# Residual adds moved to VectorE in the output stage, feed-forward tiles normed inside it, down weights loaded in parts, and layer 1's output weights loaded during the recurrence

### What is the reference?

```python
for layer in range(2):
    g = norm_gains[layer]
    h = rmsnorm(x, g[0])
    y = gdn_mla_mixer(h, ...) if layer == 0 else rglru_mixer(h, ...)   # ends in "@ w_out"
    x = x + rmsnorm(y, g[1])
    h = rmsnorm(x, g[2])
    x = x + rmsnorm(memory_cross_attention(h, mem_n, wq, wkv, wo), g[3])
    h = rmsnorm(x, g[4])
    x = x + rmsnorm(swiglu(h, w_in, w_out), g[5])

def swiglu(h, w_in, w_out):
    gate, up = jnp.split(h @ w_in, 2, axis=-1)
    return (jax.nn.silu(gate) * up) @ w_out
```

### What was edited?

It has five parts.

1. In the output stage both adds to `x_sb` are issued on VectorE, right behind the instruction that writes `tm` or `ty` (events cxm and cxy). `tm` and `ty` have one buffer each instead of two. In layer 0 VectorE waits for the residual's load (xin) where GpSimd did.
2. The first eight feed-forward tiles are normed inside the output stage, tile t in steps t+10 and t+11: ScalarE's three-instruction chain on tile t at the end of step t+10 (`frs`), VectorE's `hb` at the end of step t+11, SyncE's transpose as the last of step t+11. They go through one buffer. Gain 0 is loaded in step 2 and scaled in step 10; gain 1 is loaded in step 16 and scaled at the start of the feed-forward.
3. The down weights are loaded in eleven parts, one behind each group's loads in the first half, three behind the last.
4. In layer 1 the output stage's gains and `wout` are loaded once the last input product of the recurrence is done (`lX`, 7, 1); GpSimd issues wout's loads ahead of unit 6's products. `fA` and `fVW` are still loaded after the last product.
5. TensorE's first eight output products of layer 1 wait for unit 6's products instead of unit 7's; ScalarE and VectorE wait for unit 7's at the start of the stage.

Some buffers have moved so that these don't overlap, and the slab is 864 bytes larger.

```diff
 def ffn_pool(k, l, f):
...
-    pool.wait_ge("x", prev, 15)
-    for q in range(2):
-        pool.dma(f["wout"][:, q * 11:(q + 1) * 11, :], w_out[:, q * 11:(q + 1) * 11, :]).then_inc(
-            k.landed("wout%d" % q, ("ffn", l)), 16)
     for half in range(2):
         for g in range(0 if half else 2, 11):
             ffn_load(k, l, f, half, g)
+            if half == 0:
+                for q in ((g - 2,) if g < 10 else (8, 9, 10)):
+                    pool.dma(f["wout"][:, 2 * q:2 * q + 2, :], w_out[:, 2 * q:2 * q + 2, :]).then_inc(
+                        k.landed("wout0", ("ffn", l), q), 16)
...
 def ffn_h(k, l, f, t):
     dve = k.dve
-    dve.wait_ge("ssd", ("ffn", l), t // 8 * 8 + 7)
-    dve.wait_ge("rs", ("ffn", l), t // 8)
-    if t >= 2:
-        dve.wait_ge("fhT%d" % (t % 2), l, t - 2)
+    dve.wait_ge("frs", l, min(t, 8))
+    if t >= 8:
+        dve.wait_ge("ssd", ("ffn", l), 15)
+    if t >= 1 and t != 9:
+        dve.wait_ge("fhT%d" % ffn_buf(t), l, ffn_back(t))
...
 def ca_sp(k, l, f, free):
     sp = k.sp
     if free is not None:
         sp.wait_ge(*free)
-        ca_gains(k, l, f)
         ca_scores_load(k, l, f)
         ca_values_load(k, l, f)
...
+def ca_pool(k, l, f):
+    k.pool.wait_ge("cO", l, 15)
+    ffn_load(k, l, k.ff, 0, 0)
+    ffn_load(k, l, k.ff, 0, 1)
...
 def ca_dve(k, l, f, mev):
...
             dve.wait_ge("cms", l, s)
-            if s >= 2:
-                dve.wait_ge("x", tag, s - 2)
-            dve.stt(f["tm"][s % 2][:, :], k.bank(0, 2), f["rsm"][:, s:s + 1], f["gm"][:, :], ALU.mult,
+            if s >= 1:
+                dve.wait_ge("cxm", l, s - 1)
+            dve.stt(f["tm"][:, :], k.bank(0, 2), f["rsm"][:, s:s + 1], f["gm"][:, :], ALU.mult,
                     ALU.mult).then_inc(k.up("cmt", l, s))
+            if l == 0:
+                dve.wait_ge("xin%d" % (s // 2))
+            dve.wait_ge("cmt", l, s)
+            dve.tt(k.x[:, s, :], k.x[:, s, :], f["tm"][:, :], ALU.add).then_inc(k.up("cxm", l, s))
...
 def rglru(k, prev):
     f = lru_map(k)
+    k.ca = ca_map(k, f["mix_top"])
...
-    return mix_out_xattn(k, 1, LT, f["mT"], ca_map(k, f["mix_top"]), w_o, ("lm", 7, 1),
-                         lambda i: [("lm", 7, 1)])
+    mix_out_xattn(k, 1, f["mT"], k.ca, ("lm", 7, 1),
+                  lambda i: [("lconv", 7, 1), ("lm", 6 if i < 8 else 7, 1), ("lti", 7, 1)])
```

More of the change, by code:

```diff
@@ L419, in ffn_pool, with ffn_gain, ffn_buf, ffn_back @@
             ffn_load(k, l, f, half, g)
+            if half == 0:
+                for q in ((g - 2,) if g < 10 else (8, 9, 10)):
+                    pool.dma(f["wout"][:, 2 * q:2 * q + 2, :], w_out[:, 2 * q:2 * q + 2, :]).then_inc(
+                        k.landed("wout0", ("ffn", l), q), 16)
         for i in range(half * 8, half * 8 + 8):
             post_pool(k, ("ffn", l), i)
-def ffn_gains(k, l, f):
-    for i in range(2):
-        gain_load(k, f["gains"][i], ("ffn", l, i), k.dram["norm_gains"][l, 4 + i, :])
+def ffn_gain(k, l, f, i):
+    gain_load(k, f["gains"][i], ("ffn", l, i), k.dram["norm_gains"][l, 4 + i, :])
+def ffn_buf(t):
+    return 0 if t < 8 else t % 2
+def ffn_back(t):
+    return t - 1 if t <= 8 else t - 2
 def ffn_turn(k, l, f, i):
     sp = k.sp
+    b = ffn_buf(i)
     sp.wait_ge("h", ("ffn", l), i)
[L433 to L436, removed]
+    if i >= 1 and i != 9:
+        sp.wait_ge("fhT%d" % b, l, ffn_back(i))
+    sp.dma_t(f["hT"][:, :, (i % 8) * 128:(i % 8 + 1) * 128], f["hb"][b][:, :]).then_inc(
+        k.landed("fhT%d" % b, l, i), 16)
 def ffn_sp(k, l, f):
@@ L442, in ffn_sp, with ffn_norm_act @@
         ffn_turn(k, l, f, i)
-def ffn_sq_act(k, l, f, prev, half):
+def ffn_norm_act(k, l, f):
     act = k.act
-    for t in range(half * 8, half * 8 + 8, 2):
-        act.wait_ge("x", prev, t)
-        if t >= 2:
+    for t in range(8, 16, 2):
+        act.wait_ge("cxy", l, t)
+        if t >= 10:
             act.wait_ge("ssa", ("ffn", l), t - 2)
@@ L495, in ffn_pe @@
     for half in range(2):
-        for i in (6, 7):
-            pe.wait_ge("fhT%d" % (i % 2), l, half * 8 + i)
+        if half == 0:
+            pe.wait_ge("fhT0", l, 7)
+        else:
+            pe.wait_ge("fhT0", l, 14)
+            pe.wait_ge("fhT1", l, 15)
         n = 0
@@ L783, in ca_map @@
     f["PT"] = [m("PT%d" % i, [8, 128], BF16) for i in range(2)]
-    f["tm"] = [m("tm%d" % i, [D], F32) for i in range(2)]
-    f["ty"] = [m("ty%d" % i, [D], F32) for i in range(2)]
+    f["tm"] = m("tm", [D], F32)
+    f["ty"] = m("ty", [D], F32)
     f["junk"] = m("junk", [D], BF16)
@@ L790, in ca_map @@
         f[n] = [m(n + "%d" % i, [4], F32) for i in range(2)]
+    f["end"] = m.top
     return f
@@ L820, in ca_sp @@
         sp.wait_ge(*free)
-        ca_gains(k, l, f)
         ca_scores_load(k, l, f)
         ca_values_load(k, l, f)
-    for s in range(1, 18):
+    for s in range(1, 19):
         i = s - 1
@@ L837, in ca_sp @@
                 k.landed("cPT%d" % (i % 2), l, i), 16)
+        if s == 2:
+            ffn_gain(k, l, k.ff, 0)
         if s == 16:
             sp.wait_ge("cO", l, 15)
[L840 to L851, removed]
[L852 to L865 removed]
+            ffn_gain(k, l, k.ff, 1)
+        if s >= 11:
+            ffn_turn(k, l, k.ff, s - 11)
+def ca_pool(k, l, f):
+    k.pool.wait_ge("cO", l, 15)
+    ffn_load(k, l, k.ff, 0, 0)
+    ffn_load(k, l, k.ff, 0, 1)
 def ca_pe(k, l, f, mT, mev):
@@ L986, in ca_dve, with mix_out_xattn @@
             dve.wait_ge("cys", l, i)
[L987 to L989 removed]
+            if i >= 1:
+                dve.wait_ge("cxy", l, i - 1)
+            dve.stt(f["ty"][:, :], k.bank(4, 2), f["rsy"][:, i:i + 1], f["gy"][:, :], ALU.mult,
                     ALU.mult).then_inc(k.up("cyt", l, i))
[L991 to L1006 removed]
+            dve.wait_ge("cyt", l, i)
+            dve.tt(k.x[:, i, :], k.x[:, i, :], f["ty"][:, :], ALU.add).then_inc(k.up("cxy", l, i))
+        if s == 10:
+            gain_scale(k, k.ff["gains"][0], ("ffn", l, 0))
+        t = s - 11
+        if 0 <= t < 8:
+            ffn_h(k, l, k.ff, t)
+def mix_out_xattn(k, l, mT, f, free, mev):
+    k.ff = ffn_map(k, l, f["end"])
     ca_sp(k, l, f, free)
[L1008 removed]
+    ca_pool(k, l, f)
     ca_pe(k, l, f, mT, mev)
[L1010 to L1011 removed]
+    ca_act(k, l, f, mev)
+    ca_dve(k, l, f, mev)
     return ("xa", l)
```

155 lines of the change are left out of this document (61 added, 94 removed).

### What does the profiler show before the change?

One profiled execution on the slowest core, in us unless ns is written; L12 is line 12 of the kernel. 1 busy time (PEld: TensorE's weight loads), 2 busy tenths in 40 slices (PEclk: granted clock), 3 DMA queues, 4 the chain that ended last, 5 costly groups with the idle time before them and its releaser, 6 DMA issues.

```text
span 2995.9 us, 31890 instructions; the slowest of 8 cores (2971.7 to 2995.9 us)
## 1 busy us (share of the span) xinstructions
PE 2093.6 (70%) x10909; PEld 1000.4 (33%) x10909; DVE 1235.4 (41%) x1714; ACT 990.3 (33%) x1940; POOL 483.0 (16%) x334
## 2 busy tenths in 40 slices
PE   1777566663555458855998998765419845997998
PEld 0322233332444333322443443322103312443443
DVE  3666544433444436761231111447726761221211
ACT  1564233432333334431121111556625531121111
POOL 0000000000222213330112103002113330112102
PEclk9998778875667569977999999787659977998999
DMA  8111289874122352257523630301042256624631
GB/s 151 43 45 31 46 142 166 149 144 112 32 49 50 61 191 53 43 88 115 71 43 49 79 43 14 44 7 15 0 109 41 43 98 105 78 39 96 84 43 57
DMA packets 410859, 214.64 MB, mean 72 GB/s; under 512 B 268998, under 2 KB 390024, under 8 KB 409548
## 3 DMA queue, kind: packets, MB, share of 16 engines
q0 software_dynamic: 130976, 90.20, 21.5%
q1 hardware_dynamic: 279724, 122.40, 18.4%
HBM read 219.99 MB, written 16.96 MB: 79 GB/s over the span
## 4 chain that ended last, share of the span: by engine, by line
PE 48%; DVE 17%; DMA 12%; ACT 8%; issue 8%; SPq 6%; POOL 1%; DVEq 0%; ACTq 0%; POOLq 0%
PE ps L100 48%; SPq L169 5%; DVE xc L136 4%; DMA hT<-hb 2%; ACT junk L116 2%; ACT P L116 2%; DVE hb L136 2%; DVE mx L147 1%; DVE tm L136 1%; DVE nb L131 1%; DMA W<-xa_wkv 1%; DMA Td<-Y 1%; DVE A L153 1%; DMA wout<-o_w_out 1%; DMA PT<-P 1%
## 5 line engine op out<-in xcount | busy, mean ns | idle before, releaser
L100 PE MATMUL ps<-hT,wg 128*128 128x512 bf16 x1408 | 339.1, 384 | 122.4 <-DMA hT<-hb 92.3
L127 DVE TENSOR_TENSOR actT<-tmp,ps 128x512 bf16<-128x512 f32 x176 | 121.1, 688 | 558.3 <-PE ps L100 519.6
L100 PE MATMUL ps<-hT,wu 128*128 128x512 bf16 x1408 | 334.1, 380 | 0.0
L100 PE MATMUL ps<-wout,actT 128*128 128x512 bf16 x1408 | 304.5, 379 | 4.0 <-DVE actT L127 4.0
L116 ACT ACTIVATE tmp<-ps 128x512 f32<-128x512 f32 x176 | 105.1, 597 | 487.8 <-PE ps L100 487.7
L100 PEld LDWEIGHTS ps<-hT,wg 128*128 128x128 bf16 x1408 | 138.8, 99 | 293.2 <-issue 130.9
L116 ACT ACTIVATE junk<-ps 128x1024 bf16<-128x1024 f32 x96 | 98.1, 1022 | 339.7 <-PE ps L100 339.7
L100 PEld LDWEIGHTS ps<-wout,actT 128*128 128x128 bf16 x1408 | 137.5, 98 | 171.0 <-issue 5.8
L100 PEld LDWEIGHTS ps<-hT,wu 128*128 128x128 bf16 x1408 | 138.4, 98 | 168.3 <-issue 3.8
L100 PE MATMUL ps<-fVW,PT 128*128 128x512 bf16 x512 | 121.1, 392 | 51.1 <-DMA PT<-P 51.1
L100 PE MATMUL ps<-fA,xhT 128*128 128x512 bf16 x512 | 120.7, 391 | 37.0 <-ACT P L116 33.4
(11 more groups left out here) (277 smaller groups left out, 3352.2 us busy)
## 6 DMA issues: line engine op xcount, KB each, us to landing
wg<-ffn_w_in POOLq DMA_DIRECT2D x44, 512.0 KB, 6.1
wu<-ffn_w_in POOLq DMA_DIRECT2D x44, 512.0 KB, 7.9
wout<-ffn_w_out POOLq DMA_DIRECT2D x4, 2816.0 KB, 29.3
xs<-x SPq DMA_DIRECT2D x16, 512.0 KB, 4.8
W<-xa_wkv POOLq DMA_DIRECT2D x8, 1024.0 KB, 13.0
x_sb<-x SPq DMA_DIRECT2D x8, 1024.0 KB, 17.3
y<-x_sb SPq DMA_DIRECT2D x4, 2048.0 KB, 8.2
W<-xa_wq POOLq DMA_DIRECT2D x4, 1024.0 KB, 12.0
```

What stands on the lines that cost most here:

```text
L100: ins = self.h.matmul(out, a, b, start=(start and i == 0), stop=(stop and i == n - 1))
L127: return self.h.tensor_tensor(out=out, in0=in0, in1=in1, op=op)
```

### What were the times without the change?

| | us |
|---|---|
| median of 3 runs | 3002.18 (2996.91 to 3011.71) |
| the profiled execution, slowest core | 2996.93 |
| its span (first to last instruction) | 2995.9 |
| PE busy / DVE / ACT / POOL, share of the span | 70% / 41% / 33% / 16% |
| chain that ended last: PE / DVE / DMA / ACT | 48% / 17% / 12% / 8% |
| PE waiting for `hT<-hb` transposes, whole run | 92.3 |
| PE waiting for `wout<-o_w_out`, whole run | 52.0 |

### Faster or slower?

The kernel now needs 4.0% less time.

| | before | after |
|---|---|---|
| median of 3 runs, us | 3002.18 | 2882.08 (2879.85 to 2883.05) |
| ratio, with 95% interval | | 0.9596 [0.9570, 0.9622] |
| profiled execution / its span, slowest core, us | 2996.93 / 2995.9 (core 3) | 2879.85 / 2878.8 (core 1) |

What follows compares the result with a forecast made beforehand. VectorE's 12.48 us output-stage steps, with hb and nb stalled by GpSimd adds, set the pace; TensorE waits after them. Gains 52.7 + 47.5 + 36.3 = 136.5 us took 2996.93 to 2860, plus 5.3 to 2865; range 2848 to 2900.

Steps and rivals of the forecast that it cites:

- Adds on VectorE: Output stage: moving GpSimd's two adds to VectorE ends the stalls of hb and nb; a step falls from 12.48 to 11.60 us.
- second rival: Output stage: the stalls are not GpSimd's and stay, 87 us, total near 2952 us; chance 0.04.
- One feed-forward tile a step: Output stage from step 11: one more VectorE operation of 1.20 us, steps of 12.80; first ri to last 173.4 us.
- The tail: From the output stage's last ri to the first feed-forward product: 17.7 to 20.5 us, taken as 20.5.
- third rival: Output stage: TensorE's clock falls to its lower level, steps of 19.4 us, total near 3081 us; chance 0.03.
- The loads beside the transposes: Late output stage: first feed-forward weight loads may delay a transpose of P, 2.9 us at most, taken as 1.
- first rival: Late output stage: loads outlast 15.8 us, last three steps' transposes of P late, up to 9 us a layer, near 2883; chance 0.10.
- Entry of layer 1: Start of layer 1's output stage: early wout load gains 37.8 us, less 1.5 for late fA and fVW: 36.3 us.
- three terms: Gains of 52.7 us in layer 0's output stage, 47.5 in layer 1's and 36.3 at layer 1's entry.
- Down weights in parts: First feed-forward half: eleven part loads fit beside the groups' loads with 2 us of cover a group; cost nothing.
- fourth rival: First feed-forward half: the parts of the down weights fall behind, 16 us a layer, total near 2897 us; chance 0.05.

Runs made afterwards that it cites:

- adds_on_gpsimd: The changed kernel with both residual adds of the output stage back on GpSimd: median 2894.56 us, ratio 0.9627 to the kernel before.
- loads_last: The changed kernel with the first two feed-forward weight loads after the last transpose of P, the other two after the eighth tile's: 2864.40 us, ratio 0.9531 to before.
- norm_after_stage: The changed kernel with the eight feed-forward tiles squared, normed and transposed after the output stage again: ratio 0.9743 to the kernel before.
- late_output_weights: The changed kernel with layer 1's wout loaded after the last recurrent product again, gains still early: ratio 0.9707 to the kernel before.
- split_loads: The changed kernel with two feed-forward weight loads after tile 12's transpose of P, two after the eighth feed-forward tile: ratio 0.9571 to the kernel before.

### Why was the prediction right, and what it mis-sized?

**Adds on VectorE: right.** 11.60 us was forecast, 11.52 measured, with hb at 1.28 and nb at 0.17 us; adds_on_gpsimd brings both stalls back. The second rival (2952) is out.

**One feed-forward tile a step: right.** 12.80 forecast, 12.65 to 13.14 measured. First ri to last: 173.4 us forecast, and 173.5 and 173.0 measured where no load lies in the stage (loads_last). The tail was 20.5 forecast, 19.6 and 19.3 measured; its last product was slow again (6.39 us), as taken. The granted clock was 0.99 from 1150 to 1300 us, and 1.00 in the later steps alone (1241 to 1291 us), where TensorE was busy for 42.11 of 50 us. So the third rival (3081) is out.

**The loads beside the transposes: the step that failed.** The prediction allowed "2.9 us at most, with 1.3 us of the loads left by then; I take 1". It took 7.56 us as the longest transpose, let only the one of tile 13, near the loads' end, be held, and priced the product behind it at 3.61 us. What TensorE waited for was tile 12's, 2 us behind the loads' start: it took 10.08 us. TensorE, idle for 8.31 us, then worked at a granted 0.59, which added 2.42 (6.03 - 3.61). The slack in the step took up part of this; 5.7 us came through (15.90 against 10.2 where no load lies there). The stage took 179.6 and 179.5 us: 6 a layer over the 173.4, where 1 was allowed. This is close to the first rival, which had a chance of 0.10: the loads did last longer than 15.8 us (18.7), but one late product made the loss, not three transposes 2.9 us late each, and it came to two thirds of that rival's 9 us. With the tails 1 us shorter, feed-forward started 199.2 and 198.8 us after the first ri instead of 194.9: 8.2 us in both layers.

**Entry of layer 1: right.** 36.3 us forecast; the time from the last recurrent product to the first ri is 28.8, against 66.2 - 36.3 = 29.9. The 1.5 us allowed for late `fVW` weren't needed: it landed in 12.3 us instead of 23.3.

**The time before, mis-sized by its core.** All three terms took the slowest core of one execution as the time before: 247.6, 242.4 and 66.2 us. The medians of the eight cores are 244.1, 240.8 and 62.9, together 8.4 us less to gain. Sum: 136.5 - 8.2 - 8.4 + 1.1 (entry) = 121.0 us, which is the gain by the table. That the time came out at the first rival's 2883 is therefore partly luck: half of what was missing came from this term.

**Down weights in parts: right that they cost nothing, incomplete on what they give.** The products take 154.08 us and wait for no part, so the fourth rival (2897) is out. The cover was thinner than the 2 us forecast, though: a part landed 11.6 us (median) after its issue, which on core 1 comes 1.73 us behind the group's first load, so 13.3 of some 13.8 us a group. But "cost nothing" hides that the parts are needed: with two loads at the old place the last hT takes 17.76 us, 30 us in all. In the forecast this gain stands unseen inside the tail, where hT's transpose was put at 3.1 us without a word on what had left its way. The prediction put the rest of the long stretch before down to the eight tiles that are normed only then. The chain of the kernel before, between the second and the third row, shows that two hT transposes beside the down weights were most of it, and that 7.56 us was not the longest transpose on record:

```profile
1345.12 19.12 DMA hT<-hb
...
1365.75 18.31 DMA hT<-hb
```

Undone one at a time, the parts are worth by the table's columns 17.4 us (adds), 42.6 (norm inside the stage), 29.0 (down weights in parts) and 30.8 (early weights): 119.8 in sum, against 121.0 for the whole change. So close a match is partly luck, since in adds_on_gpsimd and norm_after_stage the loads also held other transposes. By whole times they come to 17, 47, 30 and 39; there the first column's differences and the spread of the cores are in it. Part 5 and the early gains were undone in no run. late_output_weights keeps both, and its entry takes 59.6 us against 62.9 before, so some 3 us may be theirs; that is not shown.

### What carries over to other kernels?

A DMA on which an engine waits, such as a transpose in every step of a pipeline, has to be checked against every bulk load that goes out near it: look up when the load is issued, find the first transposes behind that moment, and price each at its worst. Loads with slack go behind the last such transpose; here two waits and no other change gave 13.6 us more (2878.03 to 2864.40). And take "time before" from the median of the cores, with the slowest core as its bound.

### What did the runs show of the hardware?

- A transposing DMA of SyncE's queue that goes out shortly behind the four 512 KB loads of GpSimd's queue takes 10.08, 10.03, 10.24 (norm_after_stage) or 11.06 us (adds_on_gpsimd) instead of some 3. Two such loads were enough for 9.9 us (split_loads). Beside the two down-weight loads it was 17.76 us, and 19.12 and 18.31 in the kernel before. The Trainium skill, page "DMA: Bandwidth & Descriptors", section "Queues, rings and completion order", says that each DMA engine takes turns between its queues packet by packet; a transpose that takes longer beside loads of another queue agrees with it, and the order of the packets is shown by no run here.
- A wait of TensorE of 8.31 us cost more than itself: the 16 matmuls behind it took 6.03 us at a granted clock of 0.59, not 3.61 at 1.00.
- Where VectorE's `hb` or `nb` meets an add on GpSimd, the later starter is held, whichever it is: an add on GpSimd of 2.35 us became 3.25, and even an operation on 128x4 elements, `nb`, took 1.34 us instead of 0.17.
